# Weight chunks stored as two planes of 4 KB rows, in a decoder layer on eight cores

### What does this kernel compute?

```python
def reference(x, ...):
    hn = rmsnorm(x, pre_mix_norm[l])
    m = hybrid_mixer(hn, w_in[l], ...)       # q, k, v, x_lru, g_lru = split(hn @ w_in)
    x = x + rmsnorm(m, post_mix_norm[l])     # stick-breaking attention and a gated recurrence, then @ w_out
    hn = rmsnorm(x, pre_ffn_norm[l])
    f = swiglu_ffn(hn, w_ffn_gate[l], w_ffn_up[l], w_ffn_down[l])
    return x + rmsnorm(f, post_ffn_norm[l])

def swiglu_ffn(hn, w_gate, w_up, w_down):
    return (jax.nn.silu(hn @ w_gate) * (hn @ w_up)) @ w_down
```

### Which lines change?

Every 1 MB chunk, of 128 rows of 8 KB in DRAM, now lies there as two planes of 128 rows of 4 KB each (the first plane holds the first half of every partition's row). One transfer still loads it into the same slot, now with 256 rows of 4 KB. The pieces that were loaded singly before (halves of the first xT and the last w_down chunk, the first w_x chunk) follow the planes, and the first w_x chunk now comes in three transfers (a quarter, a quarter and a half) instead of two. Bytes, places in SBUF, plan, slots and all arithmetic are the same.

```diff
@@ -395,31 +397,26 @@
                 if before[key] is not None:
 
                     sp.wait_ge(*before[key])
-                src = source[key[0]]
-                if len(src.shape) == 3:
-                    src = src[key[1]]
-                else:
-                    src = (src if key[0] == "gates" else src[key[1]]).rearrange(
-                        "p a b n -> p (a b n)" if key[0] == "gates" else "p a b -> p (a b)")
+                src = source[key[0]][key[1]]
                 s = place[key][0]
                 if key == ("wx", 0):
-                    sp.dma_start(slots[s][:, 0:CHUNK // 4], src[:, 0:CHUNK // 4]).then_inc(first_quarter, 16)
-                    x_slot, x_src = chunk("xT", 0), xT[0].rearrange("p a b -> p (a b)")
+                    sp.dma_start(slots[s][:, 0:HALF // 2], src[0][:, 0:HALF // 2]).then_inc(first_quarter, 16)
+                    x_slot = chunk("xT", 0)
                     for k in range(2):
-                        part = slice(k * CHUNK // 2, (k + 1) * CHUNK // 2)
-                        sp.dma_start(x_slot[:, part], x_src[:, part]).then_inc(first_half if k == 0
-                                                                               else loaded[place["xT", 0][0]], 16)
-                    sp.dma_start(slots[s][:, CHUNK // 4:], src[:, CHUNK // 4:]).then_inc(loaded[s], 16)
+                        sp.dma_start(x_slot[:, k * HALF:(k + 1) * HALF], xT[0][k]).then_inc(
+                            first_half if k == 0 else loaded[place["xT", 0][0]], 16)
+                    sp.dma_start(slots[s][:, HALF // 2:HALF], src[0][:, HALF // 2:]).then_inc(second_quarter, 16)
+                    sp.dma_start(slots[s][:, HALF:], src[1]).then_inc(loaded[s], 16)
                     continue
                 if key == ("xT", 0):
                     continue
                 if key == ("down", 4 * GROUPS - 1):
 
-                    half = CHUNK // 2
-                    sp.dma_start(slots[s][:, 0:half], src[:, 0:half]).then_inc(last_half, 16)
-                    sp.dma_start(slots[s][:, half:], src[:, half:]).then_inc(loaded[s], 16)
+                    sp.dma_start(slots[s][:, 0:HALF], src[0]).then_inc(last_half, 16)
+                    sp.dma_start(slots[s][:, HALF:], src[1]).then_inc(loaded[s], 16)
                 else:
-                    sp.dma_start(slots[s], src).then_inc(loaded[s], 16)
+                    sp.dma_start(slots[s].rearrange("p (a n) -> p a n", a=2), src.rearrange("a p n -> p a n"))\
+                        .then_inc(loaded[s], 16)
                 if key == RESID_AFTER:
 
                     sp.wait_ge(weight_split, TB)
@@ -799,6 +796,8 @@
 
                 if h == 0:
                     act.wait_ge(first_quarter, 16)
+                elif h == 4:
+                    act.wait_ge(second_quarter, 16)
                 else:
                     await_chunk(act, "wx", h % 4 if h < 16 else h // 4)
                 m = wx_turn[h]
@@ -1456,6 +1455,10 @@
     kt, own, groups = d // P, seq // CORES, a["w_ffn_gate"].shape[2] // nc_
     x0, w = a["x"][0], a["w_in"][0]
 
+    def chunks(t):
+
+        return np.ascontiguousarray(t.reshape(-1, P, 2, HALF).swapaxes(1, 2))
+
     def halves(t):
 
         return np.moveaxis(t.reshape(*t.shape[:-1], 2, 2, nc_), -2, -3).reshape(*t.shape[:-1], 2, 2 * nc_)
...
-    shared = {k: np.ascontiguousarray(v) for k, v in shared.items()}
+    pieces = ("gate_w", "w_x", "w_q", "w_k", "w_g", "w_v", "w_out_rows", "w_in_ffn", "w_down", "xT", "x_rows")
+    shared = {k: chunks(v) if k in pieces else np.ascontiguousarray(v) for k, v in shared.items()}
-        maps.append({k: np.ascontiguousarray(v) for k, v in mine.items()} | shared)
+        maps.append({k: chunks(v) if k in pieces else np.ascontiguousarray(v) for k, v in mine.items()} | shared)
```

More of the change, by code:

```diff
@@ L28 @@
 CHUNK = 2048
+HALF = CHUNK // 2
 RING = 13
@@ L45, in decoder_layer @@
                   w_v, w_out, w_in_ffn, w_down, out):
-    SEQ = xT.shape[3]
-    KT = xT.shape[0] * xT.shape[2]
+    SEQ = 512
+    KT = 4 * xT.shape[0]
     D = KT * P
@@ L306, in decoder_layer @@
         first_quarter = sem("first_quarter")
+        second_quarter = sem("second_quarter")
         first_half = sem("first_half")
```

### What does the profiler show before the change?

The page is one execution under the profiler, slowest core; times in us unless marked ns, Lnnn a source line. Parts: engine busy times, 40 slices in busy tenths (PEclk is TensorE's granted clock), DMA queues, the critical chain, the costliest instruction groups (busy, mean ns, idle before and its releaser), DMA issues.

```text
span 649.3 us, 6315 instructions; the slowest of 8 cores (646.5 to 649.3 us)
## 1 busy us (share of the span) xinstructions
PE 535.8 (83%) x2660; PEld 265.0 (41%) x2660; DVE 170.7 (26%) x289; ACT 169.0 (26%) x248; POOL 2.6 (0%) x13
## 2 busy tenths in 40 slices
PE   4999999999999999999999976656656665566655
PEld 3877666545685788633333321111111111111111
DVE  3796788443534621022100000000000000000002
ACT  3873987545426633301000000000000000000002
POOL 1000000000000000000000000000000000000000
PEclk9999999999999999999999999999999999999999
DMA  8999975889999999999999999999999999999991
GB/s 263 345 346 346 342 239 194 252 273 322 333 349 321 330 344 327 331 341 345 342 342 341 338 340 342 342 344 336 342 330 351 342 340 335 341 345 344 346 327 70
DMA packets 29725, 208.12 MB, mean 321 GB/s; under 512 B 3696, under 2 KB 3712, under 8 KB 4864
## 3 DMA queue, kind: packets, MB, share of 16 engines
q1 hardware_dynamic: 29264, 207.65, 94.3%
q10 hardware_dynamic: 432, 0.06, 0.1%
HBM read 207.17 MB, written 0.52 MB: 320 GB/s over the span
## 4 chain that ended last, share of the span: by engine, by line
PE 51%; DMA 43%; ACT 3%; DVE 2%; SPq 0%; issue 0%; DVEq 0%; ACTq 0%
DMA late<-w_in_ffn 17%; PE z_ps L711 9%; DMA ring<-w_down 5%; DMA ring<-w_in_ffn 5%; DMA late<-w_down 5%; PE bank L606 5%; PE z_ps L440 5%; PE z_ps L442 4%; PE z_ps L441 4%; PE bank L502 4%; DMA weights_slot<-w_in_ffn 4%; DMA wide<-w_down 4%; PE bank L440 3%; PE bank L442 3%; PE bank L441 3%; PE bank L595 3%
## 5 line engine op out<-in xcount | busy, mean ns | idle before, releaser
L711 PE MATMUL z_ps<-ring,own 128*64 128x512 f32 x352 | 83.2, 600 | 32.1 <-DMA ring<-w_in_ffn 32.1
L711 PE MATMUL z_ps<-late,own 128*64 128x512 f32 x256 | 60.8, 600 | 21.1 <-DMA late<-w_in_ffn 21.1
L606 PE MATMUL bank<-ring,h_sb 128*64 128x512 f32 x216 | 51.4, 601 | 22.7 <-DMA ring<-w_down 22.7
L711 PEld LDWEIGHTS z_ps<-ring,own 128*64 128x64 f32 x352 | 22.8, 136 | 86.8 <-DMA ring<-w_in_ffn 46.0
L440 PE MATMUL z_ps<-act,wx_hi 128*128 128x512 f32 x96 | 40.1, 418 | 9.9 <-DVE act L1063 9.7
L1031 ACT ACTIVATE silu_sb<-z_ps 128x256 f32<-128x256 f32 x6 | 2.3, 384 | 175.7 <-PE z_ps L509 175.7
L1031 ACT ACTIVATE silu_sb<-bank 128x256 f32<-128x256 f32 x5 | 1.9, 384 | 155.1 <-PE bank L509 155.1
L711 PEld LDWEIGHTS z_ps<-late,own 128*64 128x64 f32 x256 | 16.7, 136 | 60.4 <-issue 30.7
L606 PEld LDWEIGHTS bank<-ring,h_sb 128*64 128x64 f32 x216 | 14.1, 136 | 59.3 <-DMA ring<-w_down 31.2
L441 PE MATMUL z_ps<-act,wx_hi 128*128 128x512 f32 x96 | 38.0, 396 | 0.0
L442 PE MATMUL z_ps<-act,wx_lo 128*128 128x512 f32 x96 | 37.9, 395 | 0.0
(11 more groups left out here) (231 smaller groups left out, 754.4 us busy)
## 6 DMA issues: line engine op xcount, KB each, us to landing
ring<-w_in_ffn SPq DMA_DIRECT2D x45, 1024.0 KB, 33.4
late<-w_in_ffn SPq DMA_DIRECT2D x32, 1024.0 KB, 32.9
ring<-w_down SPq DMA_DIRECT2D x27, 1024.0 KB, 33.9
ring<-w_out_rows SPq DMA_DIRECT2D x13, 1024.0 KB, 8.5
late<-w_down SPq DMA_DIRECT2D x11, 1024.0 KB, 33.4
ring<-w_q SPq DMA_DIRECT2D x8, 1024.0 KB, 27.5
ring<-w_g SPq DMA_DIRECT2D x8, 1024.0 KB, 15.1
ring<-w_k SPq DMA_DIRECT2D x8, 1024.0 KB, 7.3
```

Source lines behind the costliest of these rows:

```text
L606: mm = pe.matmul(banks[c // 2][hp * OWN:(hp + 1) * OWN, :], lhs, chunk(kind, n)[:, c * NC:(c + 1) * NC], start=first, stop=last)
L711: mm = pe.matmul(ps[hp * OWN:(hp + 1) * OWN, :], lhs[:, kt, :], chunk("gu", 8 * i + n)[:, at:at + NC], start=first and kt == 0, stop=last ...
```

### How long did it take before?

| | |
|---|---|
| time, median of 3 runs | 653.94 us (652.38 to 654.56) |
| span of the profiled execution, slowest core (no time of its own is recorded for it) | 649.3 us |
| PE busy | 535.8 us (83%) |
| DVE, ACT busy | 170.7 us, 169.0 us (26% each) |
| read from HBM by one core | 207.17 MB, 320 GB/s over the span |
| DMA packets | 29725, of them 4864 under 8 KB |
| chain that ended last | PE 51%, DMA 43% |

### Faster or slower?

The changed kernel took 664.28 us (median of 4 runs, 662.37 to 665.16) against 653.59 us (4 runs) for the kernel before. That is 10.7 us or 1.6% slower by the medians. The profiled execution took 664.89 us and its slowest core spanned 663.2 us.

What follows compares the result with a forecast made beforehand. The prediction took the stream of weights to bound the kernel, at about 342 GB/s with the DMA engines saturated. A 1% better rate over 485 us saves 5 us: 653.9 - 5 = 649 us, range 636 to 661.

Steps and rivals of the forecast that it cites:

- rows of 4 KB would gain about 1% of the rate: Where 4 KB halves pass, 362 and 361 GB/s for the share against 342; 1% taken as real, 5 us less.
- the rate counts nearly one for one over some 485 us: From 150 us to the last landing, any change in the saturated transfer rate shows nearly one for one in time.
- The shallower queue: In the DMA queue: if it holds rows, only 5 or 6 chunks, 17 us, are queued, not 11; no cost.
- The adverse way: Fixed cost per row in memory or engine takes 1.5% of the rate, adds 7 us: 661 us; chance of slower 0.25.

### Why was the prediction wrong?

**The main cause.** Twice as many rows carry the same bytes, and each row takes about 9 ns of the time of the DMA engine that moves it, besides its bytes. In a saturated stretch 16 engines move 341 GB/s, so a row of 8 KB takes 16 x 8192 B / 341 GB/s = 384 ns; two rows of 4 KB at 332 GB/s take 395 ns, 10 ns more. The recorded times of the single rows in the two traces (365 to 630 us, mean over all cores) say the same: 383 ns for one of 8 KB, 197 ns for one of 4 KB, so 394 ns for two. With one core alone it was 311 ns (421 GB/s) and 320 ns (409 GB/s), 9 ns more. On a second chip it was 390 ns (336 GB/s) with rows of 8 KB, 398 ns (329 GB/s) with 4 KB, and 420 ns (312 GB/s) with four rows of 2 KB, 30 ns for three more rows. Half a GB/s of rounding is 0.6 ns in each of these. So 8 to 11 ns a row fit all cases. The slower kernel is the sum: a rate 2.1% lower over the 480 us from 150 us on makes 10.2 us, and 10.7 were measured.

**What of the change does it.** The number of rows, and nothing else that was tried. With rows of 4 KB lying next to each other, and no planes, the ratio to the kernel before was 1.014; with the planes loaded by two transfers, each from one contiguous 512 KB, 1.011; with rows of 8 KB and at most five chunks queued, 0.997; with rows of 2 KB, 1.052 (one run).

**The step that failed: rows of 4 KB would gain about 1% of the rate.** The prediction read 362 and 361 GB/s (the rate divided by the busy share) from two short windows of 2 and 4 us in which halves with 4 KB rows pass, and set them against the 342 of the long stretch. In long windows the rate was 2.6% lower (332 against 341 GB/s), not 1% higher. The sign was wrong, and with it the forecast of 649 us. Neither window is a steady state: one lies in the filling of the pipe and the other where the last transfers run out, with a share of 0.87. Neither holds rows of 4 KB alone, either: in 630 to 634 us, 61 of the 279 packets are rows of 8 KB, 0.5 of the 1.26 MB. And both were read on one core. The same windows of the same trace on others (6 to 8 us on core 3, 630 to 634 us on core 5), and the packets of the second window on core 1, the one that was read:

```profile
6.00:8.00 2.00, 0.00 (x0) 0.00 (x0) 0.11 (x1) 0.00 (x0) 0.00 (x0) 1.00 0.94 231
```

```profile
630.00:634.00 4.00, 3.07 (x16) 0.90 (x12) 0.42 (x1) 1.87 (x3) 0.00 (x0) 1.00 1.02 308
```

```profile
DMA packets 279, 1.26 MB, mean 314 GB/s; under 512 B 33, under 2 KB 33, under 8 KB 218
```

Over the eight cores the rate for the share goes from 229 to 362 GB/s in the first window and from 302 to 361 in the second, with means of 316 and 336, under the 342 of the long stretch; core 1 has the highest in both. So the gain that was read was the chance of one core. The prediction had a warning: a window of 4 us with rows of 8 KB, also early on, had the same 365 GB/s at a share of 1.01. Such windows scatter by more than the effect sought, and that should have taken the gain to nothing, not to 1%.

**The step that held: the rate counts nearly one for one over some 485 us.** The prediction said that from 150 us on whatever alters the saturated rate shows in the time. (It had the DMA engines busy at 9 tenths from the fifteenth of the 40 slices on; the row has that from the tenth, which starts at 146 us and fits its 150 us better.) 338 to 331 GB/s over 480 us gave 10.2 us, and 10.7 were measured. With a loss of 2.1% in place of the gain of 1%, its sum would have given 653.9 + 10.2 = 664.1 us.

**The shallower queue.** The prediction reckoned that, if the queue holds rows and not bytes, only 5 or 6 chunks, 17 us, would be queued where there had been 11, and said that it would cost nothing. There were 7.2 chunks, 22.9 us from issue to landing. With the kernel before made to keep at most five chunks in the queue nothing was lost: ratio 0.9974 (0.9952 to 0.9997). The size was off, and the conclusion held.

**The adverse way was the true one, and too cheap.** The prediction named a fixed cost per row as the way to a slower kernel, with 1.5% of the rate, 7 us and 661 us. It was 2.1%, 10.7 us and 664.28 us, outside its range of 636 to 661. The 1.5% stood on no row: the trace of the kernel before had no long stretch with 4 KB rows, so there was nothing to size this from. The range should have been wider on that side, since the doubled number of rows was certain.

The Trainium skill, in "DMA: Bandwidth & Descriptors", section "Why small descriptors are slow (HBM only)", names a fixed overhead of about 3 cycles for every packet inside the DMA engine, and descriptor metadata of 32 bytes to be fetched for every operation. At the 850 MHz that the same page gives for the fabric, 3 cycles are an estimate of 3.5 ns. The runs agree that there is a fixed cost for each row, but at 8 to 11 ns it is more than twice that estimate, and it is felt at 4 KB, where that section works its example with 256 B. No run here parts the engine's own overhead from the fetch of its descriptors, from a cost that the memory has for each row, or the reading side from the writing side: the rows were halved in DRAM and in SBUF at once.

### What carries over to other kernels?

In a kernel that is bound by its loads, keep the longest contiguous row that the slot can take: with rows of 8 KB, halving them cost 2.1 to 2.9% of the rate and quartering them 7%, while the place of the rows in DRAM (two ways were tried), the order in which they were fetched, and the number of transfers in flight (five of 1 MB were enough) made no difference that helped. Before a small gain is read from a window, look for another window of the same length in which the thing is absent, and look at the same window on the other cores; if the first shows the same rate, or the cores scatter by more than the gain, the window is too short. And when a term has no row to size it, what certainly changes (here the count of rows) should weigh more than what might.

### What did the runs show that was not expected?

- The cost of a row does not hide behind the shared limit. Alone a core moved 421 GB/s, with all eight at work 341 (on another chip), so something shared slows each row of 8 KB from 311 to 384 ns; yet the second row costs 9 ns in the one case and 10 in the other. (By the recorded times of the single rows it is 13 ns alone, but there they overlap: the share is 1.01 and 1.03.) One might expect the cost to be hidden while an engine waits for what is shared. It adds instead; why was not tried. "HBM Reference" of the Trainium skill, in "Specifications (TRN2)", has about 425 GB/s for a core that streams alone and about 358 for each of a pair; the traces agree with the first (421) and lie 5% under the second (341).
- The queue is not limited by rows alone, nor by bytes alone. It held about 1,390 rows in 10.9 transfers before and 1,860 rows in 7.2 transfers after. With rows of 2 KB a landing took 18.0 us, which at 312 GB/s is 5.4 transfers or 2,740 rows.
- The share of busy DMA time says nothing of such a loss. It is 1.00 at 341, 332, 329 and 312 GB/s; only the GB/s beside it tells them apart.
